# A recurrence scan whose output and state products share one moving operand under 128 stationary columns, with inputs and values turned by transposes

## What was changed

Output and state products that have the same moving operand become one. The scores for the outputs and the token-order keys lie side by side in one tile (`YK`), as do the couplings for the outputs and the token-order inputs (`YB`), so that 128 stationary columns meet the values, or the solved part, once (`both`), where there were two products of 64 columns. The output then holds outputs in one half of the partitions and state in the other, in an order that depends on `h`; VectorE takes both by halves. Outputs from the old state move from level 1 to level 2, and the level at which each joined product runs is seen in `rwkv_pe`. The scaled inputs get tiles of their own (`BF`), the values are copied by GpSimd into a tile with the directions side by side (`VF`), and both are turned by four transposes instead of eight products with the identity. The couplings' mask is applied in two instructions instead of one.

```diff
@@ -1225,14 +1225,16 @@
         tile_read.skip(dve, 4)
     scan_a, scan_b = Room(0, KD * T, x_all), Room(rest_at + NRC)
     KR = [ring[q][:, :].rearrange("p (d j a t) -> p d j a t", d=2, j=4, a=2) for q in range(2)]
-    NTS = [ring[2 + q][:, :].rearrange("p (s h j a t) -> p s h j a t", s=2, h=2, j=2, a=2) for q in range(2)]
+    YB = [ring[2 + q][:, :].rearrange("p (j b t) -> p j b t", j=4, b=4) for q in range(2)]
     XP = [[scan_a.take(512).rearrange("p (b k c) -> p b k c", b=2, k=2) for _ in range(2)] for _ in range(2)]
-    SC1 = scan_a.take(1024).rearrange("p (h j a t) -> p h j a t", h=2, j=4, a=2)
+    YK = scan_a.take(1536).rearrange("p (j b t) -> p j b t", j=4, b=6)
+    NT = scan_a.take(512).rearrange("p (s h j t) -> p s h j t", s=2, h=2, j=2)
     X = scan_a.take(512).rearrange("p (j h t) -> p j h t", j=4, h=2)
-    RS1 = scan_a.take(512).rearrange("p (d j v) -> p d j v", d=2, j=4)
-    RS2 = scan_a.take(512).rearrange("p (h j v) -> p h j v", h=2, j=4)
-    KTOK, BTOK = (scan_a.take(512).rearrange("p (j h f) -> p j h f", j=4, h=2) for _ in range(2))
-    VT = [room.take(512).rearrange("p (j h v) -> p j h v", j=4, h=2) for room in (scan_a, scan_b)]
+    RS = scan_a.take(512).rearrange("p (a j v) -> p a j v", a=2, j=4)
+    VT = [scan_a.take(512).rearrange("p (j h v) -> p j h v", j=4, h=2) for _ in range(2)]
+    by_direction = lambda t: t.rearrange("p j (d t) -> p j d t", d=2)
+    BF = [scan_b.take(512).rearrange("p (j d t) -> p j d t", j=4, d=2), by_direction(GT[0][:, :, 0:P])]
+    VF = by_direction(GT[1][:, :, P:2 * P])
     KFT = [scan_b.take(512).rearrange("p (j d t) -> p j d t", j=4, d=2) for _ in range(2)]
     ST = scan_b.take(512).rearrange("p (d j v) -> p d j v", d=2, j=4)
     PM = scan_b.take(512).rearrange("p (d j t) -> p d j t", d=2, j=4)
@@ -1241,12 +1243,13 @@
 
...
-    x_ready, nt_ready, xt_last = signal("inverse_ready"), signal("couplings_ready"), signal("turned_inverse_last")
...
-    tok_read, keys_read, values_in = signal("tokens_read"), signal("keys_read"), signal("right_side_values_done")
+    tok_read, keys_read, values_in = signal("tokens_read"), signal("keys_read"), signal("values_term_done")
...
+    values_set = signal("values_set")
 
...
 
-    def quads(out, lhs, rhs, js, start=lambda j: True, stop=lambda j: True):
+    def quads(out, lhs, rhs, js, start=lambda j: True, stop=lambda j: True, once=False):
 
         for j in js:
-            for d in range(2):
-                for h in range(2):
-                    ins = M.matmul(out(j, d, h), lhs(j, d, h), rhs(j, d, h), start=start(j), stop=stop(j))
+            for a in range(2):
+                for b in range(2):
+                    d, h = (b, a) if once else (a, b)
+                    ins = M.matmul(out(j, d, h), lhs(j, d, h), rhs(j, d, h), start=start(j) and (h == 0 or not once),
+                                   stop=stop(j) and (h == 1 or not once))
         return ins
 
     def rwkv_pe(pe):
...
-            b = lambda j, d, h: bT[d][HALF[h], j, chunk_at(d, i)]
+            b = lambda j, d, h: BF[i % 2][HALF[h], j, d, :]
...
@@ -1288,26 +1293,17 @@
             quads(lambda j, d, h: psum[4 + h][HALF[d], P * j:P * j + P], lambda j, d, h: KFT[i % 2][HALF[h], j, d, :],
                   lambda j, d, h: KR[i % 2][HALF[h], d, j], ALL).then_inc(scores_done.sem, 1)
 
-        def turn_keys(i):
+        def turn(source, bank):
             for j in ALL:
-                ins = M.transpose(VALUE_BANK[:, P * j:P * j + P], KFT[i % 2][:, j].rearrange("p d t -> p (d t)"), ident)
-            ins.then_inc(tok_done.sem, 1)
-
-        def turn_by_product(i, bank, source):
-            for j in ALL:
-                for d in range(2):
-                    ins = M.matmul(bank[HALF[d], P * j:P * j + P], source(d)[:, j, chunk_at(d, i)], ident,
-                                   start=True, stop=True)
+                ins = M.transpose(bank[:, P * j:P * j + P], source[:, j].rearrange("p d t -> p (d t)"), ident)
             ins.then_inc(tok_done.sem, 1)
 
         def forward(s, i, lv):
             pe.wait_ge(x_ready)
-            if lv == 1:
-                pe.wait_ge(nt_ready)
             for j in of(s):
                 M.transpose(psum[2 * s + j % 2][:, 256:384], X[:, j, :, :].rearrange("p h t -> p (h t)"), ident)
             quads(lambda j, d, h: psum[2 * s + d][HALF[h], 64 * (j % 2):64 * (j % 2) + 64],
-                  lambda j, d, h: NTS[i % 2][HALF[d], s, h, j % 2, 0, :], lambda j, d, h: X[HALF[d], j, h, :], of(s))\
+                  lambda j, d, h: NT[HALF[d], s, h, j % 2, :], lambda j, d, h: X[HALF[d], j, h, :], of(s))\
                 .then_inc(p_done.sem, 1)
 
         def step(i, s, lv):
...
-            quads(right, lambda j, d, h: SC1[HALF[d], h, j, 0, :], value(i), ALL, start=lambda j: j == 0, stop=never)\
+            quads(right, lambda j, d, h: YK[HALF[d], j, 2 + h, :], value(i), ALL, start=lambda j: j == 0, stop=never)\
                 .then_inc(values_in.sem, 1)
 
...
             quads(lambda j, d, h: psum[4 + h][HALF[d], 256 + 64 * j:320 + 64 * j],
                   lambda j, d, h: XP[i % 2][j // 2][HALF[h], j % 2, 1, 64 * d:64 * d + 64],
-                  lambda j, d, h: RS1[HALF[h], d, j, :], ALL).then_inc(sa_done.sem, 1)
-
-        y = lambda j, d, h: psum[6 + d][HALF[h], 64 * j:64 * j + 64]
-        new = lambda j, d, h: psum[6 + d][HALF[h], 256 + 64 * j:320 + 64 * j]
-        solved = lambda j, d, h: RS2[HALF[d], h, j, :]
+                  lambda j, d, h: RS[HALF[h], d, j, :], ALL).then_inc(sa_done.sem, 1)
+
+        both = lambda j, d, h: psum[6 + d][:, 256 * h + 64 * j:256 * h + 64 * j + 64]
+        y = lambda j, d, h: psum[6 + d][HALF[1 - h], 256 * h + 64 * j:256 * h + 64 * j + 64]
+        solved = lambda j, d, h: RS[HALF[d], h, j, :]
+
+        def outputs_and_state_values(i):
+            quads(both, lambda j, d, h: YK[HALF[d], j, 4 * h:4 * h + 2, :].rearrange("p b t -> p (b t)"), value(i), ALL,
+                  start=lambda j: j == 0, stop=never, once=True).then_inc(values_in.sem, 1)
+
+        def outputs_values(i):
+            quads(y, lambda j, d, h: YK[HALF[d], j, 1 + 3 * h, :], value(i), ALL, start=lambda j: j == 0, stop=never)\
+                .then_inc(values_in.sem, 1)
 
         def outputs_old(i):
-            quads(y, lambda j, d, h: KR[i % 2][HALF[h], d, j, 1, :], state, ALL, start=lambda j: j == 0, stop=never)\
+            pe.wait_ge(values_in)
+            quads(y, lambda j, d, h: KR[i % 2][HALF[h], d, j, 1, :], state, ALL, start=never, stop=never)\
                 .then_inc(keys_read.sem, 1)
 
-        def outputs_values(i):
+        def outputs_and_state_solved(i):
             pe.wait_ge(keys_read)
-            quads(y, lambda j, d, h: SC1[HALF[d], h, j, 1, :], value(i), ALL, start=never, stop=never)
+            quads(both, lambda j, d, h: YB[i % 2][HALF[d], j, 2 * h:2 * h + 2, :].rearrange("p b t -> p (b t)"), solved,
+                  ALL, start=never, stop=lambda j: j == 3, once=True).then_inc(out_done.sem, 1)
 
         def outputs_solved(i):
-            quads(y, lambda j, d, h: NTS[i % 2][HALF[d], j // 2, h, j % 2, 1, :], solved, ALL, start=never,
+            pe.wait_ge(keys_read)
+            quads(y, lambda j, d, h: YB[i % 2][HALF[d], j, 1 + h, :], solved, ALL, start=never,
                   stop=lambda j: j == 3).then_inc(out_done.sem, 1)
-
-        def state_values(i):
-            quads(new, lambda j, d, h: KTOK[HALF[d], j, h, :], value(i), ALL, start=never, stop=never)
-
-        def state_solved(i):
-            quads(new, lambda j, d, h: BTOK[HALF[d], j, h, :], solved, ALL, start=never, stop=never)
 
...
@@ -1374,11 +1375,12 @@
             forward(0, i, 1)
             if i:
                 pe.wait_ge(tok_read, 2)
-            turn_by_product(i, VALUE_BANK, lambda d: vT)
+            pe.wait_ge(values_set)
+            turn(VF, VALUE_BANK)
             forward(1, i, 1)
             pe.wait_ge(tok_read)
             if i:
-                outputs_old(i - 1)
+                outputs_and_state_values(i - 1)
             step(i, 0, 1)
             if i:
                 solve(i - 1)
@@ -1386,10 +1388,8 @@
             forward(0, i, 2)
             forward(1, i, 2)
             if i:
-                outputs_values(i - 1)
+                outputs_old(i - 1)
             step(i, 0, 2)
-            if i:
-                state_values(i - 1)
             step(i, 1, 2)
             forward(0, i, 3)
             forward(1, i, 3)
...
             scores_k(i)
             step(i, 0, 3)
-            if i:
-                state_solved(i - 1)
             step(i, 1, 3)
             forward(0, i, 4)
             forward(1, i, 4)
             if i:
-                outputs_solved(i - 1)
+                outputs_and_state_solved(i - 1)
             step(i, 0, 4)
             step(i, 1, 4)
             forward(0, i, 5)
@@ -1418,11 +1416,11 @@
             if i:
                 pe.wait_ge(state_ready)
             if more:
-                turn_keys(i)
```

(83 more changed lines are left out.)

## The computation

```python
def rwkv7_scan(r, w, k, v, kk, b, s0):
    def step(s, inp):
        r_t, w_t, k_t, v_t, kk_t, b_t = inp
        sa = jnp.einsum('bhvk,bhk->bhv', s, kk_t)
        s = s * w_t[:, :, None, :] - sa[..., None] * b_t[:, :, None, :] + v_t[..., None] * k_t[:, :, None, :]
        return s, jnp.einsum('bhvk,bhk->bhv', s, r_t)
    xs = tuple(jnp.moveaxis(u.astype(jnp.float32), 1, 0) for u in (r, w, k, v, kk, b))
    s, ys = lax.scan(step, s0, xs)
    return jnp.moveaxis(ys, 0, 1).astype(dt), s
...
    for d in range(2):
        y_c, s_c = rwkv7_scan(*rwkv_dir_inputs(prep_c, d), s0)
        y_l, _ = rwkv7_scan(*rwkv_dir_inputs(prep_l, d), s_c)
```

## Where the time went without the edit

| what | value |
|---|---|
| time, median of 3 runs | 3153.53 us (3150.5 to 3157.37) |
| the profiled execution | 3165.54 us, span 3163.8 us |
| PE, DVE, ACT, POOL busy, share of the span | 93%, 60%, 36%, 12% |
| first and last matmul of the scan | 359.2 us and 630.1 us after the span's start |
| solve copies by ACT (L1442) | 120 of 598 ns mean |
| solve updates by DVE (L1494) | 120 of 445 ns mean |
| instructions, PE matmul records | 64297, 27902 |

### One profiled run, no edit

One profiled execution on the slowest core, in us unless ns is written; L12 is line 12 of the kernel. 1 busy time (PEld: TensorE's weight loads), 2 busy tenths in 40 slices (PEclk: granted clock), 3 DMA queues, 4 the chain that ended last, 5 costly groups with the idle time before them and its releaser, 6 DMA issues. The chain is left out here.

```text
span 3163.8 us, 64297 instructions
## 1 busy us (share of the span) xinstructions
PE 2936.0 (93%) x27902; PEld 2405.8 (76%) x27902; DVE 1892.8 (60%) x3068; ACT 1143.9 (36%) x2054; POOL 390.9 (12%) x276
## 2 busy tenths in 40 slices
PE   6999799979999999999979999989988999988998
PEld 4777577768788877787767887877777787877787
DVE  3134655576555552473678986357768655776854
ACT  4111444444111121243554443245353425445242
POOL 1332000224334300342001000010000000000000
PEclk9999899989999999999999999989988999997999
DMA  8652000021121211121002222322101222210222
GB/s 315 258 213 81 2 4 5 5 99 54 53 66 60 66 60 60 58 67 47 1 21 74 93 93 87 106 74 80 48 4 48 88 93 69 74 36 3 74 87 80
DMA packets 62741, 229.88 MB, mean 73 GB/s; under 512 B 7457, under 2 KB 7969, under 8 KB 62241
## 3 DMA queue, kind: packets, MB, share of 16 engines
q1 hardware_dynamic: 62496, 226.26, 21.1%
HBM read 224.14 MB, written 2.10 MB: 72 GB/s over the span
## 5 line engine op out<-in xcount | busy, mean ns | idle before, releaser
L2720 DVE SCALAR_TENSOR_TENSOR x_all<-arena,vec,x_all 128x512 f32<-128x512 f32 x240 | 180.0, 750 | 10.4 <-ACT arena L2842 3.2
L371 PE MATMUL bank<-h_high_ffn,w_high_ffn 128*128 128x256 f32 (+1 forms) x656 | 169.2, 340 | 7.0 <-ACT arena L1940 7.0
L371 PE MATMUL bank<-h_low,w_high_ffn 128*128 128x256 f32 (+1 forms) x656 | 168.7, 338 | 0.0
L371 PE MATMUL bank<-h_high_ffn,ring_low 128*128 128x256 f32 (+1 forms) x656 | 167.2, 335 | 0.0
L1990 DVE SCALAR_TENSOR_TENSOR bank<-arena,vec,bank 128x512 f32<-128x512 f32 (+1 forms) x220 | 150.2, 701 | 25.5 <-DVE bank L1988 0.2
L2107 DVE SCALAR_TENSOR_TENSOR arena<-arena,vec 128x512 f32<-128x512 f32 x176 | 132.3, 752 | 21.9 <-ACT arena L2067 16.4
L371 PE MATMUL bank<-h_high_b,w_high_b 128*128 128x512 f32 x320 | 131.2, 410 | 13.8 <-DVE ring_low L2054 7.9
L371 PE MATMUL bank<-h_high_d,w_high_d 128*128 128x512 f32 x336 | 136.1, 405 | 4.3 <-ACT arena L2847 4.3
L371 PEld LDWEIGHTS bank<-h_high_ffn,w_high_ffn 128*128 128x128 f32 x656 | 123.3, 188 | 20.5 <-issue 7.3
L371 PEld LDWEIGHTS bank<-h_low,w_high_ffn 128*128 128x128 f32 x656 | 125.2, 191 | 13.7
L371 PEld LDWEIGHTS bank<-h_high_ffn,ring_low 128*128 128x128 f32 x656 | 123.7, 189 | 14.2
(11 more groups left out here) (615 smaller groups left out, 7630.4 us busy)
## 6 DMA issues: line engine op xcount, KB each, us to landing
arena<-in_ada_w_dram SPq DMA_DIRECT2D x96, 512.0 KB, 6.1
ring<-in_ffn_up_dram SPq DMA_DIRECT2D x88, 512.0 KB, 3.3
ring<-in_d_branch_dram SPq DMA_DIRECT2D x56, 512.0 KB, 3.3
ring<-in_ffn_down_dram SPq DMA_DIRECT2D x48, 512.0 KB, 3.3
ring<-in_d_in_dram SPq DMA_DIRECT2D x32, 512.0 KB, 3.4
ring<-in_ab_in_dram SPq DMA_DIRECT2D x19, 512.0 KB, 7.3
ring<-in_c_in_dram SPq DMA_DIRECT2D x17, 512.0 KB, 3.4
ring<-in_d_join_dram SPq DMA_DIRECT2D x16, 512.0 KB, 3.3
```

The costliest lines, as they stand in the source:

```text
L371: ins = M.matmul(bank_of(tile % 2 if pair is None else pair, seg), w[:, at], x(k, seg), start=first, stop=last)
L2720: ins = V.scalar_tensor_tensor(y, halves2(cpad[i][:, tap:tap + LAT]), w, y, ALU.mult, ALU.add)
```

## Forecast, written ahead of the run

TensorE, mixed with each solve level's round trip, was taken to bound the scan; 0.3 + 0.2 + 0.4 = about 0.9 us a chunk, times 11, about 9 us, gave 3144 us, 8 in 10 between 3130 and 3155.

## Timing with the edit

Change in run time: +0.54%.

The kernel became slower: 3168.28 us (3167.5 to 3173.58) beside 3152.02 us before (3147.05 to 3161.72), a ratio of 1.0054 (95% interval 1.0041 to 1.0067), or 16.3 us. The scan, from its first to its last matmul, went from 270.9 us (359.2 to 630.1) to 284.1 us (359.6 to 643.7). Each scan is that of one profiled execution; the one of the kernel before took 3165.54 us, longer than any of its timed ones, so the scans are a second sign beside the times and not a measure of the same sharpness.

The account below looks back on a forecast made before the run.

Parts of the forecast that it names:

- the size of the joined product: In the scan, a joined product fills two quarters per record, like the old-state product, and was sized at 1.0 us.
- The gain that it set against this: In the scan, two separate products at 0.56 us each become one: 0.1 us saved a pair, 0.2 us a chunk.
- The stronger opposite case: Scan: if loading 128 stationary columns does not hide, a joined product takes 1.7 us; kernel 3160 us, slower; chance 0.13.
- The turns: Two turns a chunk use transposes: 0.86 us of TensorE work goes, about 0.3 us of it counts.
- VectorE by halves: VectorE reads outputs and state in 1.4 us more a chunk; 0.4 us of it delays the turn at the chunk's end.
- The stalls: TensorE's 0.47 us stall behind a dense run of records partly goes with 64 records fewer: say 0.4 us a chunk.

## Afterwards

### Why the prediction was wrong

**The main cause.** The joined product, 128 stationary columns on 64 rows, costs more than the two products of 64 columns that it replaces. With the joins alone undone the kernel took 0.9982 of the time before; with them 1.0054: the joins cost 0.72%, 22.7 us (0.50 to 0.95% by the ends of the two intervals), and the scan shows the same (284.1 us against 261.4 us). With the same joins but the operands exchanged, so that 64 columns are stationary and 128 move, the kernel took 0.9971 of the time before. So it is the side on which the 128 columns stand that makes the kernel slow.

The scan runs in chunks, and each chunk begins with the transposes of level 1 of its solve. Their starts in the traces give the mean of ten chunks:

| kernel | start of the second and of the twelfth chunk (us) | one chunk (us) |
|---|---|---|
| before | 382.83, 606.63 | 22.38 |
| after | 382.01, 617.74 | 23.57 |
| after, joins undone | 379.72, 595.21 | 21.55 |
| after, operands exchanged | 383.35, 596.38 | 21.30 |
| before, with VectorE reading by halves | 379.71, 607.58 | 22.79 |

TensorE's granted clock was 1.00, its upper level of 2.4 GHz, from 382 to 595 us in all five, so the clock has no part in these differences.

**The step that failed** is the size of the joined product. The prediction took 1.0 us for it, from the product with the old state, which issues a record every 32 ns (31 in 1.00 us) and works on two quarters of the array; a joined record, it said, fills two quarters too. But a record of the old-state product loads 64 columns and fills one quarter, the two quarters taking turns, while a joined record loads 128 columns and fills two by itself. The two are not the same work: 32 joined records took 1.86 us, 58 ns each, and 1.91 us with the row halves changed every four records. A load of 64x64 shows 134 ns in the trace, one of 64x128 shows 188 ns, 54 ns more. The Trainium skill, in "TensorE: Matmul & The Clock Gate", section "LDWEIGHTS (loading the stationary operand)", says that a load goes with its columns, at columns / 1.2 in ns, and not with its rows; for 64 columns more that would be 53 ns, an estimate from the page's figure, and the difference of these two loads agrees. Their full lengths do not (the rule gives 53 and 107 ns), and the scan's transposes load 128 columns in 140 to 143 ns on average. That the longer load is what spaces the joined records is not shown: the load's length and the quarters that a record fills changed together.

**The gain that it set against this** was mis-sized less. It counted 1.12 us for the two separate products, at 0.56 us each; one behind the other, at the place of the joined one, they took 1.03 us. So a join in this form was never worth 0.1 us; it lost 0.83 us in itself. Level 4 of the solve became 1.16 us longer (4.48 us against 3.32 us with the joins undone). The rest of that, 0.33 us, lies at the borders: the joined product starts 0.39 us behind the start of the 16 loads in front of it (those of the half product, `forward`), where separate ones start after 0.23 us, and from the end of the joined product to the next level it is 1.10 us against 0.93 us. In level 1 the join lost 0.99 us (5.12 us against 4.13 us). That makes 2.15 us a chunk, 24 us in 11 chunks; the means of ten chunks give 2.02 us, 22 us, beside the 22.7 us measured. With the operands exchanged the forecast gain of about 0.1 us a pair did come: 0.87 us against 1.03 us for the two separate products, and 21.30 us against 21.55 us a chunk.

**The stronger opposite case** (a load of 128 columns that does not hide, a joined product of 1.7 us, 3160 us, a chance of 0.13) was right in direction and near the size of the product, 1.86 us. The time came out above it because the product took longer still, the borders were not in it, and the separate products were cheaper than 0.56 us each. Its mechanism, the load, stays open as said above. The trace before had a warning: loads of 128 float32 columns for products are there in the dense stages, at 188 to 191 ns on the profile page before, beside the 134 ns of the scan's.

**The turns** were right in size: four transposes took 0.42 us and eight 0.86 us, where turns by products had taken 0.85 us each.

**VectorE by halves** was right: predicted 0.4 us a chunk, 4.4 us. An instruction on 64 partitions took as long as one on 128 (two for the state 1.38 us, one 0.68 us), and put alone into the kernel before, the halves made it 1.0016 of its time, about 5 us, with 0.59 us of waiting in front of the turn and 0.41 us more a chunk (22.79 us against 22.38 us).

**The stalls** did not go, they moved. The prediction hoped for 0.4 us a chunk from a stall of 0.47 us that the trace before shows in front of a step. TensorE's waits at "issue" in front of such loads fell, from 362 us on. From the view of waits (total us, times, longest us), first of the kernel before, then of the kernel after:

```profile
PEld bank L1269 <- issue: 31.2, 153, 0.6
PEld bank L1308 <- DVE x_all L1494: 3.6, 11, 0.5
PEld bank L1308 <- issue: 3.6, 14, 1.1
```

```profile
PEld bank L1273 <- issue: 22.1, 131, 0.3
PEld bank L1304 <- DVE x_all L1492: 15.9, 34, 0.5
```

The first rows fell by 9.1 us, but the transposes that open a level (L1308, then L1304) now wait 34 times for VectorE's update of the inverse, where they waited 11 times before. Together the waits are 38.4 us before, 38.0 us after and 37.2 us (22.8 and 14.4) with the joins undone and so with the 64 records a chunk back. The diff has a reason for the move: it took the products from between the two steps of levels 2 and 3, so that both steps now stand together there, as they did in level 4 before, and TensorE has no other work while VectorE finishes. No run changes that order alone.

**All but the join** came out near the forecast: 0.7 us a chunk, 7.7 us, were forecast for the turns, the stalls and the halves, and with the join undone the kernel gained 0.18% (0.09 to 0.28%), 5.7 us. In the traces that is 0.83 us a chunk (21.55 us against 22.38 us), of which 0.40 us lie in level 1, where the values are turned (0.3 us forecast for that). As the waits did not fall, the sum is near in part by luck; no run has the turns, or the new order of the levels, by itself.

### What to carry to other kernels

Joining two products under one moving operand saves instructions. Here that saved no time: the separate records, each on a quarter of the array, issued every 16 ns, the joined ones every 58 ns. Price a joined product by its stationary columns: look in the trace for a product of that very shape, or at least for the load of that width, and not for a product that covers as much of the array. Where one side of a product is twice as wide as the other, try it with the wide side moving; here that alone turned a loss of 0.54% into a gain of 0.29%, at the price of an output that comes transposed and that a real kernel would still have to arrange. And when a stall goes, look for the wait that comes in its place: a wait of one name fell by 9.1 us here, and the sum of the waits by 0.4 us. The Trainium skill, in "TensorEngine Tiling (Array Packing)", section "Performance Considerations", advises to swap stationary and streaming operand and tile the columns where the streaming side has 64 columns or fewer; the run with exchanged operands agrees, 0.87 us against 1.86 us a product.

### What the runs showed of the hardware that was not expected

A float32 product with 64 rows and 128 stationary columns issued at 58 ns a record with 64 moving columns, and at 60 ns with the row halves taken four records at a time: changing the half more often gained under 2 ns a record. The exchanged form, 64 stationary and 128 moving columns on quarters, issued at 27 ns a record (0.87 us for 32), although it has the same products. In level 4 the joined product also began 0.16 us later behind the 64x64 loads in front of it than separate products did, and the next level 0.17 us later behind it; whether the change of the load's shape costs this, no run tells.
